# Attention scores from rounded high and low halves of q and k, and one branch's q turned eight steps later

**Profiler page.** The page is one execution under the profiler, slowest core; times in us unless marked ns, Lnnn a source line. Parts: engine busy times, 40 slices in busy tenths (PEclk is TensorE's granted clock), DMA queues, the critical chain, the costliest instruction groups (busy, mean ns, idle before and its releaser), DMA issues.

```text
span 1253.7 us, 18492 instructions
## 1 busy us (share of the span) xinstructions
PE 1227.2 (98%) x6016; PEld 996.3 (79%) x6016; DVE 768.9 (61%) x1456; ACT 638.1 (51%) x1079; POOL 72.0 (6%) x151
## 2 busy tenths in 40 slices
PE   7999999999999999999999999999999999999996
PEld 6888888887777888888878888888877678888885
DVE  5555557656867675555575555575677686655555
ACT  5444446556664364444364444465666735444442
POOL 4300000420000000000000000024000000000000
PEclk8999999999999999999989999999999999999998
DMA  8644553533334454455455545544433344654553
GB/s 324 232 179 177 199 201 135 210 135 135 123 116 161 173 194 175 181 201 201 169 202 201 201 182 186 189 154 170 148 122 135 110 169 159 215 201 174 194 182 136
DMA packets 31597, 220.94 MB, mean 176 GB/s; under 512 B 3504, under 2 KB 4144, under 8 KB 5552
## 3 DMA queue, kind: packets, MB, share of 16 engines
q1 hardware_dynamic: 30384, 214.60, 46.6%
q10 hardware_dynamic: 1120, 5.57, 1.3%
q0 software_dynamic: 32, 0.00, 0.0%
HBM read 218.58 MB, written 1.05 MB: 175 GB/s over the span
## 4 chain that ended last, share of the span: by engine, by line
PE 94%; DVE 2%; issue 2%; ACT 1%; DMA 1%; DVEq 0%; ACTq 0%; SPq 0%
PE G L1235 22%; PE G L1237 22%; PE G L1236 22%; PE O L1237 3%; PE O L1235 3%; PE O L1236 3%; PE SC L1237 3%; PE SC L1236 3%; PE SC L1235 3%; PE T L1408 2%; PE SC L1418 2%; PE T L1312 2%; PE O L1469 1%; PE T L1251 1%; DMA raw<-stream 1%
## 5 line engine op out<-in xcount | busy, mean ns | idle before, releaser
L848 DVE TENSOR_TENSOR wlo<-raw,whi 128x1024 fp32r<-128x1024 f32 x398 | 471.4, 1227 | 291.4 <-ACT whi L508 290.1
L508 ACT ACTIVATE whi<-raw 128x1024 fp32r<-128x1024 f32 x398 | 399.1, 1053 | 245.0 <-PE G L1237 122.9
L1235 PE MATMUL G<-whi,xhi 128*128 128x512 f32 x1184 | 469.7, 397 | 7.1 <-DVE xlo L872 7.1
L1237 PE MATMUL G<-whi,xlo 128*128 128x512 f32 x1184 | 460.2, 389 | 0.0
L1236 PE MATMUL G<-wlo,xhi 128*128 128x512 f32 x1184 | 459.6, 388 | 0.0
L1235 PEld LDWEIGHTS G<-whi,xhi 128*128 128x128 f32 x1184 | 223.6, 189 | 54.7 <-DVE xlo L872 7.6
L1237 PEld LDWEIGHTS G<-whi,xlo 128*128 128x128 f32 x1184 | 223.6, 189 | 46.7
L1236 PEld LDWEIGHTS G<-wlo,xhi 128*128 128x128 f32 x1184 | 224.0, 189 | 42.6
L566 ACT ACTIVATE shared_q<-G,stat 128x256 f32<-128x256 f32 x88 | 41.9, 476 | 170.2 <-PE G L1237 167.1
L917 DVE SCALAR_TENSOR_TENSOR shared_q<-shared_q,G 128x256 f32<-128x256 f32 x88 | 36.7, 417 | 98.9 <-ACT shared_q L566 98.9
L660 ACT ACTIVATE probs<-sm,stat 128x256 f32<-128x256 f32 (+2 forms) x128 | 51.9, 407 | 53.6 <-DVE stat L1042 53.6
(11 more groups left out here) (170 smaller groups left out, 996.6 us busy)
## 6 DMA issues: line engine op xcount, KB each, us to landing
raw<-stream SPq DMA_DIRECT2D x201, 1024.0 KB, 4.8
gates<-w_in ACTq DMA_DIRECT2D x2, 2048.0 KB, 9.4
x<-x_in SPq DMA_DIRECT2D x2, 512.0 KB, 7.2
out<-x SPq DMA_DIRECT2D x4, 256.0 KB, 2.0
small<-small_in ACTq DMA_DIRECT2D x2, 414.5 KB, 3.1
const<-const_in SPq DMA_DIRECT2D x1, 689.0 KB, 13.9
z<-final_in SPq DMA_DIRECT2D x1, 512.0 KB, 3.5
kvcT<-kvcT ACTq DMA_DIRECT2D x2, 255.0 KB, 3.8
```

Of the source, the lines that this page charges most:

```text
L508: act.activation(whi[s][:, c : c + PART], raw[s][:, c : c + PART], ACT.Copy).then_inc(hi_done, 1)
L848: dve.tensor_tensor(wlo[s][:, c], raw[s][:, c], whi[s][:, c].bitcast(F32), ALU.subtract).then_inc(lo_done, 1)
L1235: pe.matmul(o, ahi, bhi, start=first, stop=False)
L1237: return pe.matmul(o, alo, bhi, start=False, stop=last)
```

**Starting point.**

- median of the runs: 1256.89 us
- the profiled execution: 1255.47 us, span 1253.7 us
- mean granted TensorE clock: 0.992
- TensorE busy: 1227.2 us, 98% of the span
- VectorE busy: 768.9 us, 61%
- ScalarE busy: 638.1 us, 51%
- GpSimd busy: 72.0 us, 6%

**Computes.**

```python
# NSA branch: one q, three sets of keys (8 heads in 2 groups of 4)
q = partial_rope(q.reshape(B, S, G, R, HEAD_DIM), cos, sin) * (HEAD_DIM ** -0.5)
s_c = jnp.einsum('bqgrd,bngd->bgrqn', qb, kc)      # compressed blocks: 15 keys
s_s = jnp.einsum('bqgrd,bgqtd->bgrqt', qb, k_s)    # selected blocks
s_w = jnp.einsum('bqgrd,bkgd->bgrqk', qb, k_w)     # sliding window
# DSA branch (the latent branch): another q, one shared set of keys
s = jnp.einsum('bqhd,bqkd->bhqk', qb, kg)          # keys chosen by the indexer's top-k
```

**Change tried.**

- `scores3` takes the place of `scores` for all 14 batches: three matmuls in `float32r` for each pair of heads and half (q high by k high, q high by k low, q low by k high), in place of one in float32. The indexer's two score steps keep `scores`.
- ScalarE's drains of `kd`, `ksw`, `qn0`, `qn1`, `qd0`, `qd1` and of the compressed keys now write the rounded half (`round_qk`); VectorE reads the same bank afterwards, subtracts, writes the low half and frees the bank (`rest_of`).
- `qhi` and `qlo` hold one q at a time. The turns `qd0` and `qd1` move from `chunk(5, 0)` to step k = 7 of the loop, behind the last scores of NSA; ScalarE rounds them behind `exps(9)`, and VectorE subtracts at the start of its step k = 8.
- `h` and `tg` move to `sm`. The compressed scores take 16 keys, one of them padding.

```diff
-    names = ["ckv", "kv", "ik", "iq", "kd", "kvc", "ksw", "qn0", "qn1", "hid", "qd0", "qd1", "gelt", "cmpo"]
-    extra = {0: ["band0"], 1: ["band1"], 2: ["yb0"], 3: ["yb1"]}
+    names = ["ckv", "kv", "ik", "iq", "kd", "kvc", "ksw", "qn0", "qn1", "hid", "gelt", "cmpo"]
+    extra = {0: ["band0"], 1: ["band1"], 2: ["yb0"], 3: ["yb1"], 7: ["qd0", "qd1"]}
...
@@ ScalarE
+                def round_qk(name, dst, src):
+                    act.wait_ge(t_filled, filled(l, name))
+                    act.activation(dst, src, ACT.Copy).then_inc(qk_hi_done, 1)
...
                 for j in range(2):
-                    drain(f"qn{j}", qnT[:, 2 * j : 2 * j + 2, :]..., turn_bank(f"qn{j}")[:, :])
+                    round_q(f"qn{j}")
...
                 drain_z(10)
-                for j in range(2):
-                    drain(f"qd{j}", qdT[:, 2 * j : 2 * j + 2, :]..., turn_bank(f"qd{j}")[:, :])
...
                         ins.then_inc(t_hi_done, 1)
+                    elif k == 7:
+                        round_q("qd0")
+                        round_q("qd1")
                     if tok:
                         split(l, at, 2 * c + 3)
@@ VectorE
+                def rest_of(name, nth, hi, lo, src):
+                    dve.wait_ge(qk_hi_done, l * 7 + nth)
+                    mark_drained(dve.tensor_tensor(lo, src, hi.bitcast(F32), ALU.subtract), name)
...
+                rest_of("kd", 1, kd_hi[:, :], kd_lo[:, :], turn_bank("kd")[:, 0:S])
                 index_scores(0)
                 split(l, at, 8)
+                rest_of("ksw", 2, hi, lo, turn_bank("ksw")[:, :])
                 index_scores(1)
                 split(l, at, 9)
+                rest_of_q("qn0", 3)
+                rest_of_q("qn1", 4)
                 split(l, at, 10)
...
                 weigh(0)
+                dve.wait_ge(qk_hi_done, l * 7 + 5)
+                mark_drained(dve.scalar_tensor_tensor(
+                    kc_lo[:, :], turn_bank("cmpo")[:, 0:16], 0.5, kc_hi[:, :].bitcast(F32), ALU.mult, ALU.subtract), "cmpo")
                 mask_and_max(1)
...
                         split(l, at, 2 * c + 2)
+                    if k == 8:
+                        rest_of_q("qd0", 6)
+                        rest_of_q("qd1", 7)
                     weigh(k + 1)
@@ TensorE
+                def scores3(si, k_hi, k_lo, pairs, qt, n):
+                    pe.wait_ge(s_drained, l * (NB + 2) + si)
+                    for j, pr in enumerate(pairs):
+                        for nth, (q, k) in enumerate(((qhi, k_hi), (qhi, k_lo), (qlo, k_hi))):
+                            for half in range(2):
+                                rows = slice(half * HD, (half + 1) * HD)
+                                ins = pe.matmul(
+                                    SC[half][:, j * n : (j + 1) * n], q[rows, pr, qt * P : (qt + 1) * P], k[rows, 0:n],
+                                    start=nth == 0, stop=nth == 2)
+                    ins.then_inc(s_filled, 1)
...
                 chunk(5, 0)
-                wait_roped(8)
-                turn("qd0", pairs_of(C_QD, [0, 1]))
-                turn("qd1", pairs_of(C_QD, [2, 3]))
                 batch_scores(0)
...
+                    elif k == 7:
+                        wait_roped(8)
+                        turn("qd0", pairs_of(C_QD, [0, 1]))
+                        turn("qd1", pairs_of(C_QD, [2, 3]))
```

More of the change, by code:

```diff
@@ L161, in trunk @@
         ident = const[:, K_ID : K_ID + P]
[L162 to L166, removed]
+        qhi = sb("qhi", [P, 4, S], F32R)
+        qlo = sb("qlo", [P, 4, S], F32R)
         hThi = [ybhi[:, 0:2, :], ybhi[:, 2:4, :]]
@@ L174, in trunk @@
         ikT = sb("ikT", [P, S])
-        kdT = sb("kdT", [P, S])
-        kswT = sb("kswT", [P, 2, S])
+        kd_hi, kd_lo = sb("kd_hi", [P, S], F32R), sb("kd_lo", [P, S], F32R)
+        ksw_hi, ksw_lo = sb("ksw_hi", [P, 2, S], F32R), sb("ksw_lo", [P, 2, S], F32R)
         zkv = sb("zkv", [P, TOKS, P])
@@ L181, in trunk @@
         sm = sb("sm", [P, 1024])
+        h = sm[:, 0:512].rearrange("p (t c) -> p t c", t=TOKS)
+        tg = sm[:, 512:1024].rearrange("p (t c) -> p t c", t=TOKS)
         probs = [sb("probs0", [P, 1024]), sb("probs1", [P, 1024])]
@@ L203, in trunk @@
         gelT = oacc[:, 0 : 2 * ROWS].rearrange("p (y n) -> p y n", y=2)
-        kcT = sb("kcT", [P, 16])
+        kc_hi, kc_lo = sb("kc_hi", [P, 16], F32R), sb("kc_lo", [P, 16], F32R)
         vc = ikd[:, 0, :, :]
@@ L249, in trunk @@
         t_hi_done = sem("t_hi_done")
+        qk_hi_done = sem("qk_hi_done")
         s_filled = sem("s_filled")
@@ L636, in drain, with round_q @@
                     mark_drained(act.activation(dst, src, kw.pop("func", ACT.Copy), **kw), name)
+                def round_qk(name, dst, src):
+                    act.wait_ge(t_filled, filled(l, name))
+                    act.activation(dst, src, ACT.Copy).then_inc(qk_hi_done, 1)
+                def round_q(name):
+                    j = int(name[-1])
+                    round_qk(
+                        name, qhi[:, 2 * j : 2 * j + 2, :].rearrange("p a t -> p (a t)"), turn_bank(name)[:, :])
                 def relu(qt):
@@ L720, in mixer @@
                 drain_z(6)
-                drain("kd", kdT[:, :], turn_bank("kd")[:, 0:S])
+                round_qk("kd", kd_hi[:, :], turn_bank("kd")[:, 0:S])
                 kvc = turn_bank("kvc")[:, :].rearrange("p (y t) -> p y t", y=2)
@@ L731, in mixer @@
                 drain_z(7)
-                drain("ksw", kswT[:, :, :].rearrange("p a t -> p (a t)"), turn_bank("ksw")[:, :])
+                round_qk("ksw", ksw_hi[:, :, :].rearrange("p a t -> p (a t)"), turn_bank("ksw")[:, :])
                 relu(1)
@@ L756, in mixer @@
                 act.wait_ge(t_filled, filled(l, "cmpo"))
[L757 to L761, removed]
+                act.activation(kc_hi[:, :], turn_bank("cmpo")[:, 0:16], ACT.Copy, scale=0.5)
+                act.activation(
+                    vc[0:N_CMP, :, :].rearrange("p g d -> p (g d)"), turn_bank("cmpo")[0:N_CMP, 64:192],
+                    ACT.Copy, scale=0.5,
+                ).then_inc(qk_hi_done, 1)
                 exps(1)
@@ L1006, in topk_round, with rest_of_q @@
                     then(ins)
+                def rest_of(name, nth, hi, lo, src):
+                    dve.wait_ge(qk_hi_done, l * 7 + nth)
+                    mark_drained(dve.tensor_tensor(lo, src, hi.bitcast(F32), ALU.subtract), name)
+                def rest_of_q(name, nth):
+                    j = int(name[-1])
+                    hi, lo = (q[:, 2 * j : 2 * j + 2, :].rearrange("p a t -> p (a t)") for q in (qhi, qlo))
+                    rest_of(name, nth, hi, lo, turn_bank(name)[:, :])
                 def selection_bias():
@@ L1036, in mask_and_max @@
                         ins = dve.tensor_tensor_reduce(
-                            sm[:, hh * w : hh * w + n], SC[hh % 2][:, (hh // 2) * n : (hh // 2 + 1) * n], bias,
+                            sm[:, hh * w : hh * w + n], SC[hh % 2][:, (hh // 2) * w : (hh // 2) * w + n], bias,
                             1.0, -3.4e38, ALU.add, ALU.max, rowmax[:, hh : hh + 1],
@@ L1112, in mixer @@
                 dve.wait_ge(const_in_sem, 16)
+                rest_of("kd", 1, kd_hi[:, :], kd_lo[:, :], turn_bank("kd")[:, 0:S])
                 index_scores(0)
                 split(l, at, 8)
+                hi, lo = (k[:, :, :].rearrange("p a t -> p (a t)") for k in (ksw_hi, ksw_lo))
+                rest_of("ksw", 2, hi, lo, turn_bank("ksw")[:, :])
                 index_scores(1)
                 split(l, at, 9)
+                rest_of_q("qn0", 3)
+                rest_of_q("qn1", 4)
                 split(l, at, 10)
@@ L1430, in batch_scores @@
                         wait_drained(pe, l, "qd0", "qd1", "kd")
-                    qT = qdT if kind == "dsa" else qnT
-                    keys = {"sel": kswT[:, 0, :], "win": kswT[:, 1, :], "cmp": kcT, "dsa": kdT}[kind]
+                    k_hi, k_lo = {
+                        "sel": (ksw_hi[:, 0, :], ksw_lo[:, 0, :]), "win": (ksw_hi[:, 1, :], ksw_lo[:, 1, :]),
+                        "cmp": (kc_hi, kc_lo), "dsa": (kd_hi, kd_lo)}[kind]
                     pairs = range(4) if kind == "cmp" else range(2 * g, 2 * g + 2)
-                    scores(b + 2, qT, keys, pairs, qt, keys_of(b))
+                    scores3(b + 2, k_hi, k_lo, pairs, qt, 16 if kind == "cmp" else keys_of(b))
                 def batch_turn(b):
@@ L1540, in mixer @@
                     pe.matmul(
-                        t[g * HD : (g + 1) * HD, 0:N_CMP], small[:, W_W2 : W_W2 + HD],
-                        gelT[:, 0, g * 16 : g * 16 + N_CMP], start=True, stop=True)
+                        t[g * HD : (g + 1) * HD, 0:16], small[:, W_W2 : W_W2 + HD],
+                        gelT[:, 0, g * 16 : g * 16 + 16], start=True, stop=True)
                 for g in range(2):
```

**Effect.** New time over old: 1.0039, so close to no change.

The changed kernel takes 1261.22 us (median of 8 runs, 1259.97 to 1263.85) against 1256.64 for the kernel before, measured beside it. The ratio is 1.0039, 95% interval 1.0030 to 1.0048: slower by 4 to 6 us. The profiled execution took 1260.44 us, span 1258.7. Forecast were 1260.4 and slower.

The account below looks back on a forecast made before the run. TensorE, 98% busy, was taken as the bound. Scores +0.65, moved turns 0 and the k = 8 wait +1.1 gave +1.75 us a layer, +3.5 for two: 1259.0 profiled, 1260.4 as median; range 1254 to 1265.

Parts of the forecast that it names:

- TensorE's queue is the bound: Whole kernel: TensorE is busy 98%, so an edit costs what it adds to TensorE's queue or makes TensorE wait.
- The price of the scores: Score matmuls: +0.14 us per 128-key batch, -0.21 at 256 keys, +0.43 compressed; together +0.65 us a layer.
- The floor: Score matmuls: a pair of weight load and matmul takes at least 0.054 us, set by the loads.
- the upper bound of 0.89: 256-key score batches: 0.82 to 0.89 us after the change, from 0.056 to 0.063 us a pair; 0.86 taken.
- The lower bound: Score matmuls, if loads were no floor and only the stream counted: -2.1 us a layer, with -0.25 at 256 keys.
- that rival: Score matmuls: loads are no floor, time follows the passes, three quarters the price; 1253.5 to 1254.9 us, chance 0.12.
- Halves overlap in the rounded format: Score matmuls: row halves overlap as in float32; the rival without overlap gives 1281 us, chance 0.07.
- The time doesn't follow the passes: Score matmuls: batch time isn't proportional to passes, as compressed scores step 0.054 us with almost nothing to stream.
- The move costs nothing: Turns of qd0 and qd1: 0.97 us leaves before batch 0's scores and returns at k = 7; no wait at gelt.
- The wait at k = 8: Turn of batch 8: TensorE waits about 1.1 us a layer for qd0's bank; rival without it 1258.2 us, chance 0.06.
- The wait for `gated` absorbs batch 13: Behind the loop: batch 13's saving only lengthens TensorE's wait for gated, to near 2.6 us from 2.46.
- The fourth, a further wait: Behind k = 8 or at gelt: another wait opens, 2 to 5 us a layer, 1265 to 1271 us; chance 0.07.

Follow-up runs that it names:

- the run with one product: Changed kernel with both q steps (ScalarE's roundings, VectorE's subtractions of qd) earlier and only the high by high product computed: 1248.89 us, ratio 0.9953.
- NSA's scores alone: Kernel before, with three products of rounded halves for the ten NSA batches only, latent branch as before: 1260.21 us, ratio 1.0027.
- the kernel before with the new order: Kernel before, with weigh(13) and the first gated ahead of unit 25's subtraction on VectorE at the loop's end: 1248.09 us, ratio 0.9937.

**Why the prediction was right, and where not.**

- **TensorE's queue is the bound.** Right. The undisturbed cost is made of TensorE's own instructions and of one wait of TensorE; 7 us more work on VectorE, the subtractions at `kd`, `ksw` and `qn` among it, made TensorE wait nowhere else.
- **The price of the scores.** Mechanism right, size too low: +0.65 a layer forecast, 1.1 measured. The floor holds: two pairs step by 0.111 us at 16 keys ((343.15 - 341.91) / 11 = 0.113 with the longer first step) and at 128, and by 0.118 at 256. But the first step of a batch is longer, 0.17 us at 128 keys and 0.23 at 256, and from the last line to the next work 0.21 pass, not 0.19; and 256 keys came at 0.91, just above the upper bound of 0.89 and not at the 0.86 taken. The lower bound had a slip of its own: by the slope of 0.39 ns a column, 256 keys would have taken 6 x 0.126 + 0.2 = 0.96 us, 0.11 less than before and not 0.25, so that bound was -1.4 a layer and not -2.1. It bears on the time of that rival alone.
- **Halves overlap in the rounded format.** Right: 0.059 us a pair at 256 keys on 64 rows, against 0.126 for that width at full height by the line through the earlier trace rows. The Trainium skill (TensorE: Matmul & The Clock Gate, The mechanism) has a weight load overlap a matmul under way only where the row group differs. For the alternating halves this trace agrees; at full height, where nothing alternates, it doesn't: by the same line (0.39 ns a column) 0.026 us a step are left for the load at 220 and at 512 columns, under the 0.056 of a pair here, so loads seem to overlap there too. The same section also lets a load be pulled ahead into a background weight buffer, and the full-height steps fit that.
- **The time doesn't follow the passes.** Right. Three products in place of one float32 product cost 1.43 times as much at 15 keys, 1.28 at 128 and 0.85 at 256. The four passes of the Trainium skill (FP8 and Floating Point Precision, TensorE Precision Notes) would make it 0.75 everywhere; only the batches of 256 keys, where the stream counts, came near.
- **The move costs nothing.** Right (134.49 against 134.52 us undisturbed), and `gelt` didn't wait.
- **The wait at k = 8.** Right in place, releaser and cause; 1.1 us forecast, 1.48 measured. VectorE was free of unit 21 3.36 us after ScalarE began it, as worked out, but the compressed exps ended 0.80 us later than before while TensorE's scores of that step began 0.39 later. Forecast was 0.15 for that lag, so it came out 0.4. The forecast took the mask of batch 9 to start right behind the scores. In the kernel before they had ended at 342.59, and the mask began at 342.93 behind a multiplication of VectorE's own, `weigh(8)`; in the changed kernel it keeps its place behind the same operation:
```profile
341.78 1.23 DVE L1061 TENSOR_TENSOR probs<-probs,fac 128x1024 f32<-128x1024 f32 x1
```
```profile
342.58 1.23 DVE L1076 TENSOR_TENSOR probs<-probs,fac 128x1024 f32<-128x1024 f32 x1
```
So the helpers' own queues set its start, and these keep their lag: the scores of batches 6 to 9 start 0.82, 0.71, 0.57 and 0.39 us later than before, their exps 0.81, 0.81, 0.81 and 0.80. TensorE gains 0.1 to 0.2 us a batch of 256 keys on helpers whose steps didn't get shorter, and so asks for the bank the earlier.
- **The wait for `gated` absorbs batch 13.** Right: 2.61 us, forecast 2.6. What this step missed: the clock can fall behind this wait, which costs 1.3 to 1.7 us. So the time of a single execution holds the undisturbed cost and the falls that it happens to meet. That the total was met within 1 us is in part luck: +3.5 was forecast and +4.6 measured by medians, but the undisturbed stretches say 5.2, with the scores' term and the wait both sized too low; and of the two profiled executions the one of the kernel before had the costlier fall (2.7 us against 1.3).

The rivals: the halves overlap, the loads are a floor, and the wait came. The fourth, a further wait, didn't come (by its 2 to 5 us a layer it would have given 1264.4 to 1270.4, where 1265 to 1271 stands); the falls of the clock stood in none of them.

**What to carry to other kernels.**

When a bank's last reader moves to another engine, look what stands ahead of the new reader in that engine's queue: here a weight unit of 3.4 us that nobody needed yet, and moving the subtraction ahead of it took the whole wait away. Count small matmuls by pairs of load and product before counting columns: here splitting a product in three paid only at 256 keys, where the stream counts. And where TensorE already waits for some microseconds once in a while, compare undisturbed stretches and remove that wait first; reordering one unit's subtraction was worth more (8.0 us) than the whole change cost, and the fastest complete kernel of this study is the old one with it, at 1248.09 us against 1256.06.

**What was not expected of the hardware.**

Waits of 2.5 to 2.6 us for `gated` were enough for the granted clock to fall behind them, but not always: 8 of 12 in the six traces ahead of the reordering, and in the same kernel in one layer and not in the other. Behind the waits of 1.25 us at batch 8 it never fell (4 places in two traces). A fall behind `gated` cost 1.3 to 1.7 us, and 2.6 in the run with one product, where TensorE waited 3.3 us and the fall lasted twice as long.

The start of layer 1, at 628 to 635 us, is another such place: TensorE waits there 2.6 to 3.0 us in every trace, with NSA's scores alone in two parts of 1.4 and 1.3. The clock fell in eight of the ten traces, and not in those of the changed kernel (a wait of 2.78 us) and of the kernel before with the new order (2.84). Between the stretches 480.1 us pass without a fall, 481.4 to 481.6 with one and 482.8 with one twice as long, whatever the kernel. What decides between two waits of the same length stays open.

The time from the NSA projection of layer 1 to the end of the span is 243.6 us in the kernels before and with NSA's scores alone, and 244.0 in all that have the change whole. The half microsecond isn't TensorE's: from the issue of the output's last transfers to the end of the span 4.4 us pass in the kernel before (1249.30 to 1253.7) and 4.9 in the changed one (1253.81 to 1258.7). Its cause stays open.
